# Two shifted norms of a two-block network: sums of squares in two parts, first slab tile by tile, second slab's weights split ahead of the root, one modulation pair moved

## The diff under test

Four things are done. (1) `squares` of "mix" and "ffn2" is split: tiles 0 and 1 (sums of the first six squared tiles) are added before the pair's `ada_sums`, tiles 6 and 7 (the last residual) behind it at "mix" and between its two halves at "ffn2". (2) Where the first slab after a norm waits for tiles one by one, TensorE takes both column blocks of a tile before the next tile. (3) The high parts of the second slab behind each norm (`z` 0 at "mix", `f2` 0 of the second column at "ffn2") are made by ScalarE ahead of the root, and the low part of its first half by VectorE ahead of the reciprocal; at "mix" the ScalarE copies stand in front of `row_out(12)`. (4) The pair 13 of the modulation is loaded, right behind pair 12, and summed at "mix" instead of inside the mixer; `warm` goes from 4 to 2 there and from 4 to 3 at "ffn2", and the turning of pair 16 moves behind the first slabs of the second SwiGLU.

```diff
@@ -214,6 +214,8 @@
                 plan.group("mod", ups[i - 2])
+            if name == "f2" and i == 0:
+                plan.group("mod", 16)
         for g in range(4):
@@ -233,6 +235,8 @@
     ffn("f1", A["w_ffn1_up"][0], A["w_ffn1_down"][0])
+    plan.ada(13)
+    plan.group("mod", 13)
     for kind, key in FIRST + FILL:
@@ -255,7 +259,6 @@
     plan.ada(16)
-    plan.group("mod", 16)
     ffn("f2", A["w_ffn2_up"][0], A["w_ffn2_down"][0])
@@ -284,7 +287,7 @@
 PAIRED = ("f1", "f1d", "f2", "f2d", "m0", "m1")
-APART = (4, 5, 6, 7, 8, 9, 10, 11, 12, 16, 17)
+APART = (4, 5, 6, 7, 8, 9, 10, 11, 12, 13, 16, 17)
 
@@ -307,7 +310,7 @@
                 + [(k, j) for k in ("gb", "b") for j in range(2)] + [("gb", 2), ("gb", 3)]
-                + [("ga", j) for j in range(4)] + [("ya", 0), ("ya", 1)], {10: 13, 13: 14, 16: 15})
+                + [("ga", j) for j in range(4)] + [("ya", 0), ("ya", 1)], {13: 14, 16: 15})
 TAPS = (("gb", 0), ("gb", 1))
@@ -380,6 +383,7 @@
         arow += [at(f"arow{2 + i}", [P, 512], F32, big + 24 * KB + 2112 * i) for i in range(2)]
+        arow.append(at("arow4", [P, 512], F32, big + 82 * KB))
         mt2 = at("mt2", [P, 2, S], F32, big + 84 * KB)
@@ -457,7 +461,7 @@
         def row_at(p):
-            return arow[p % 2 + (2 if 13 <= p < 16 else 0)]
+            return arow[4 if p == 13 else p % 2 + (2 if p in (14, 15) else 0)]
 
@@ -645,9 +649,9 @@
 
-            def ada_sums(p):
-                b = open_bank("ada", p)
-                for a in range(2):
+            def ada_sums(p, halves=(0, 1)):
+                b = open_bank("ada", p) if 0 in halves else plan.bank("ada", p)[0]
+                for a in halves:
                     r = arrived(pe, ("ada", 2 * p + a))
@@ -673,25 +677,25 @@
                     pe.wait_ge(sem, count)
-                for m in range(2):
-                    for kt in ks:
-                        if m == 0 and h:
-                            pe.wait_ge(sem, count - (ks.stop - 1 - kt))
-                        if m == 0 and ready and kt % ready[2] == 0:
-                            pe.wait_ge(ready[0], ready[1] + (k0 + kt) // ready[2] + 1)
-                        x, y = (w[i][:, kt - ks.start, m * P:(m + 1) * P] for w in (w_hi, w_lo))
-                        z = hl(k0 + kt)
-                        if b >= 10:
-                            o = bank(b - 10 + m)
-                            pe.matmul(two(b - 10 + m), x, z, start=(first and kt == ks.start), stop=False,
-                                      skip_group_check=True)
-                            mm = pe.matmul(o[:, 0:S], y, z[:, 0, :], start=False, stop=(last and kt == ks.stop - 1),
-                                           skip_group_check=True)
-                            continue
-                        for q, (a, c) in enumerate(((x, 0), (x, 1), (y, 0))):
-                            mm = pe.matmul(bank(b)[:, m * S:(m + 1) * S], a, z[c] if type(z) is tuple else z[:, c, :],
-                                           start=(first and m == 0 and kt == ks.start and q == 0),
-                                           stop=(last and kt == ks.stop - 1 and q == 2), skip_group_check=True)
+                by_tile = ready and ready[2] == 1
+                for m, kt in [(m, kt) for kt in ks for m in range(2)] if by_tile else [(m, kt) for m in range(2) for kt in ks]:
+                    if m == 0 and h:
+                        pe.wait_ge(sem, count - (ks.stop - 1 - kt))
+                    if m == 0 and ready and kt % ready[2] == 0:
+                        pe.wait_ge(ready[0], ready[1] + (k0 + kt) // ready[2] + 1)
+                    x, y = (w[i][:, kt - ks.start, m * P:(m + 1) * P] for w in (w_hi, w_lo))
+                    z = hl(k0 + kt)
+                    if b >= 10:
+                        o = bank(b - 10 + m)
+                        pe.matmul(two(b - 10 + m), x, z, start=(first and kt == ks.start), stop=False,
+                                  skip_group_check=True)
+                        mm = pe.matmul(o[:, 0:S], y, z[:, 0, :], start=False, stop=(last and kt == ks.stop - 1),
+                                       skip_group_check=True)
+                        continue
+                    for q, (a, c) in enumerate(((x, 0), (x, 1), (y, 0))):
+                        mm = pe.matmul(bank(b)[:, m * S:(m + 1) * S], a, z[c] if type(z) is tuple else z[:, c, :],
+                                       start=(first and m == 0 and kt == ks.start and q == 0),
+                                       stop=(last and kt == ks.stop - 1 and q == 2), skip_group_check=True)
                 mm.then_inc(halves_done, 1)
@@ -710,11 +714,12 @@
 
-            def squares(norm):
+            def squares(norm, tiles=(0, 1, 6, 7)):
 
                 v = NORMS.index(norm)
-                pe.wait_ge(s("sum_ready"), v + 1)
-                for k in (0, 1) if norm in LATE[:-1] else (0, 1, 6, 7):
+                if 0 in tiles:
+                    pe.wait_ge(s("sum_ready"), v + 1)
+                for k in (0, 1) if norm in LATE[:-1] else tiles:
                     if k == 6:
@@ -728,7 +733,8 @@
                                        skip_group_check=True)
-                mm.then_inc(s("ss_ready"), 1)
+                if 6 in tiles:
+                    mm.then_inc(s("ss_ready"), 1)
 
@@ -738,15 +744,19 @@
                         mod_sums(ups[i - 2])
+                    if name == "f2" and i == 0:
+                        mod_sums(16)
                 for g in range(4):
...
                         mod_sums(mods[g])
+                    if g == 3 and then not in LATE:
+                        squares(then, (0, 1))
                     if g in downs:
...
                 if then not in LATE:
-                    squares(then)
+                    squares(then, (6, 7))
                 if 4 in mods:
@@ -756,11 +766,10 @@
                 if pair:
-                    ada_sums(pair)
-                if then and then not in LATE:
-                    squares(then)
-                if pair:
-                    mod_sums(pair)
+                    squares(then, (0, 1))
+                    ada_sums(pair, (0,))
+                    squares(then, (6, 7))
+                    ada_sums(pair, (1,))
 
@@ -839,7 +848,9 @@
                         gate_sums()
-                for b, key in ((5, ("ada", 12)), (6, ("mod", 12))):
+                    if i == 9:
+                        mod_sums(13)
+                for b, key in ((5, ("ada", 13)), (6, ("mod", 13))):
                     pe.wait_ge(bank_free[b], plan.bank(*key)[1] + 1)
@@ -1262,9 +1273,10 @@
             ffn("f1", "ffn1", "mix")
-            warm(4)
+            ada_sums(13)
+            warm(2)
             mixer()
-            warm(4)
+            warm(3)
             ffn("f2", "ffn2", "attn")
@@ -1322,7 +1334,11 @@
                     return
+                if name == "ffn2":
+                    row_out(16)
                 shifted(name)
+                if name == "mix":
+                    row_out(13)
 
@@ -1365,7 +1381,8 @@
                     a, b = (name, i, 0), (name, i, 1)
-                    ahead(plan.slab[a])
+                    if a != ("f2", 0, 0):
+                        ahead(plan.slab[a])
                     if i:
@@ -1383,6 +1400,9 @@
                             fresh(then, (name + "d", g - 1), g - 1)
+                if then == "mix":
+                    split_hi(plan.slab[FIRST[0]] + 1, 0)
+                    split_hi(plan.slab[FIRST[0]] + 1, 1)
                 if 3 in downs:
@@ -1486,12 +1506,14 @@
                     n = plan.slab[(kind, key)]
-                    split_hi(n + 1, 0)
+                    if (kind, key) != FIRST[0]:
+                        split_hi(n + 1, 0)
                     if before:
...
                     yield
-                    split_hi(n + 1, 1)
+                    if (kind, key) != FIRST[0]:
+                        split_hi(n + 1, 1)
                     if kind == "ya":
@@ -1551,7 +1573,7 @@
                     ahead(plan.slab[("wo", j)])
-                row_out(16)
+                ahead(plan.slab[("f2", 0, 0)])
 
@@ -1956,6 +1978,7 @@
                 g = gains(name)
+                ahead(plan.slab[FIRST[0] if name == "mix" else ("f2", 0, 0)])
                 root(name)
@@ -2009,7 +2032,6 @@
                     norm(norm_name)
-                    mod_out(16)
 
@@ -2033,6 +2056,8 @@
                         mod_out(ups[i - 2])
+                    if name == "f2" and i == 1:
+                        mod_out(16)
                 mid_low(10)
@@ -2148,7 +2173,8 @@
                         continue
-                    ahead(plan.slab[(kind, key)])
+                    if (kind, key) != FIRST[0]:
+                        ahead(plan.slab[(kind, key)])
                     if before:
@@ -2198,6 +2224,8 @@
                         decay_logits(0)
+                    if i == 12:
+                        mod_out(13)
                 dve.memset(cv[:, :, 0:1], 0.0)
```

## What the kernel has to compute

```python
mod = c_act @ w_ada[l] + b_ada[l]
sh1, sc1, g1, sh2, sc2, g2, sh3, sc3, g3 = jnp.split(mod, N_MOD, axis=-1)
u = _modulate(_rmsnorm(h, norm_ffn1[l]), sh1, sc1)
h = h + 0.5 * g1 * _swiglu(u, w_ffn1_up[l], w_ffn1_down[l])
u = _modulate(_rmsnorm(h, norm_mix[l]), sh2, sc2)      # the norm "mix"
h = h + g2 * _hybrid_mixer(u, w_in[l], ...)
u = _modulate(_rmsnorm(h, norm_ffn2[l]), sh3, sc3)     # the norm "ffn2"
h = h + 0.5 * g3 * _swiglu(u, w_ffn2_up[l], w_ffn2_down[l])
...
_rmsnorm(x, w):  x * rsqrt(mean(x * x) + EPS) * w
_modulate(x, shift, scale):  x * (1 + scale) + shift
```

## Baseline

| | |
|---|---|
| measured, median of 3 | 1469.93 us (1468.62 to 1470.07) |
| the profiled execution's own time | 1464.99 us |
| span of the profile | 1463.2 us |
| PE (TensorE) busy | 1384.2 us, 95% |
| DVE (VectorE) busy | 907.1 us, 62% |
| ACT (ScalarE) busy | 714.3 us, 49% |
| POOL (GpSimd) busy | 727.1 us, 50% |
| chain that ended last | PE 78%, DVE 14%, ACT 5%, issue 2%, DMA 1% |
| moved from HBM | 253.75 MB read, 175 GB/s over the span |

### One profiled run, no edit

The page is one execution under the profiler, slowest core; times in us unless marked ns, Lnnn a source line. Parts: engine busy times, 40 slices in busy tenths (PEclk is TensorE's granted clock), DMA queues, the critical chain, the costliest instruction groups (busy, mean ns, idle before and its releaser), DMA issues.

```text
span 1463.2 us, 28277 instructions
## 1 busy us (share of the span) xinstructions
PE 1384.2 (95%) x11775; PEld 1251.9 (86%) x11775; DVE 907.1 (62%) x1348; ACT 714.3 (49%) x1143; POOL 727.1 (50%) x805
## 2 busy tenths in 40 slices
PE   6999999899998998999999899889999999999998
PEld 3788887888978887978888789778899999888998
DVE  3888635686977357667554577667743585676533
ACT  2555533674544334445555546545543466555442
POOL 0777643443332232647656443337665544566653
PEclk9999999999999999999999999999999999999999
DMA  9888696643344433457555643435555543455560
GB/s 336 287 272 266 202 321 227 124 151 102 106 158 149 129 115 116 158 189 231 195 180 178 209 144 120 141 107 181 188 194 195 173 130 131 155 188 182 195 196 35
DMA packets 234445, 258.19 MB, mean 176 GB/s; under 512 B 8457, under 2 KB 211663, under 8 KB 234319
## 3 DMA queue, kind: packets, MB, share of 16 engines
q1 hardware_dynamic: 230272, 252.35, 52.6%
q10 hardware_dynamic: 4047, 4.04, 1.4%
HBM read 253.75 MB, written 2.62 MB: 175 GB/s over the span
## 4 chain that ended last, share of the span: by engine, by line
PE 78%; DVE 14%; ACT 5%; issue 2%; DMA 1%; POOL 0%; DVEq 0%; SPq 0%; ACTq 0%
PE ps L692 33%; PE ps L686 22%; PE ps L688 11%; DVE w_lo L1877 3%; PE ps L931 2%; PE ps L653 1%; ACT w_hi L1290 1%; DVE arow L1902 1%; PE ps L726 1%; PE ps L975 1%; PE ps L665 1%; DVE mt L2124 1%; DMA raw<-in_w_ada 1%; DVE sil L2124 1%; PE ps L998 1%
## 5 line engine op out<-in xcount | busy, mean ns | idle before, releaser
L635 POOL TENSOR_TENSOR w_lo<-raw,w_hi 128x256 fp32r<-128x256 f32 x800 | 726.6, 938 | 718.4 <-ACT w_hi L1290 718.3
L1290 ACT CAST w_hi<-raw 128x1024 fp32r<-128x1024 f32 (+1 forms) x408 | 412.3, 1047 | 180.7 <-PE ps L692 115.9
L686 PE MATMUL ps<-u_hl,w_hi 128*128 128x512 f32 x1216 | 428.4, 396 | 10.0 <-DVE w_lo L1877 4.7
L692 PE MATMUL ps<-u_hl,w_hi 128*128 128x256 f32 x1856 | 355.4, 292 | 11.8 <-POOL w_lo L635 3.8
L1877 DVE TENSOR_TENSOR w_lo<-raw,w_hi 128x1024 fp32r<-128x1024 f32 x204 | 277.2, 1359 | 137.0 <-ACT w_hi L1290 135.7
L688 PE MATMUL ps<-u_hl,w_lo 128*128 128x256 f32 x1216 | 340.3, 280 | 0.0
L692 PEld LDWEIGHTS ps<-u_hl,w_hi 128*128 128x128 f32 x1856 | 295.1, 196 | 25.8 <-issue 10.0
L686 PEld LDWEIGHTS ps<-u_hl,w_hi 128*128 128x128 f32 x1216 | 228.4, 188 | 67.2 <-issue 14.0
L692 PE MATMUL ps<-u_hl,w_lo 128*128 128x256 f32 x928 | 265.7, 286 | 0.0
L688 PEld LDWEIGHTS ps<-u_hl,w_lo 128*128 128x128 f32 x1216 | 230.1, 189 | 0.3 <-issue 0.2
L692 PE MATMUL ps<-mid_hl,w_hi 128*128 128x256 f32 x1024 | 182.6, 282 | 0.0
(11 more groups left out here) (370 smaller groups left out, 1559.7 us busy)
## 6 DMA issues: line engine op xcount, KB each, us to landing
raw<-in_mlp_w SPq DMA_DIRECT2D x64, 1024.0 KB, 5.2
raw<-in_w_ffn_up SPq DMA_DIRECT2D x44, 1024.0 KB, 5.0
raw<-in_w_ada SPq DMA_DIRECT2D x36, 1024.0 KB, 5.5
raw<-in_w_in SPq DMA_DIRECT2D x30, 1024.0 KB, 5.4
raw<-in_w_ffn_down SPq DMA_DIRECT2D x16, 1024.0 KB, 5.2
raw<-in_attn_w_in SPq DMA_DIRECT2D x12, 1024.0 KB, 5.0
raw<-in_mlstm_w_in SPq DMA_DIRECT2D x12, 1024.0 KB, 5.1
raw<-in_w_ffn_down SPq DMA_DIRECT2D x8, 768.0 KB, 4.5
```

The costliest lines, as they stand in the source:

```text
L635: pool.tensor_tensor(w_lo[half][:, kt, :], src[:, kt, :], w_hi[half][:, kt, :].bitcast(F32), ALU.subtract).then_inc(low_ready(n, h)[0], 1)
L686: pe.matmul(two(b - 10 + m), x, z, start=(first and kt == ks.start), stop=False, skip_group_check=True)
L692: mm = pe.matmul(bank(b)[:, m * S:(m + 1) * S], a, z[c] if type(z) is tuple else z[:, c, :], start=(first and m == 0 and kt == ks.start an ...
L1290: act.copy(w_hi[t % HALVES][:, 0:k, :], src).then_inc(hi_ready, 1)
```

## Expected

TensorE was taken to bound the kernel, waiting at both norms for the chain squares, root, reciprocal, tiles. Terms -2.3 + 2.2 - 1.9 = -2.0 us from 1469.9 gave 1467.9 us, range 1462.5 to 1473.5.

## Timing with the edit

Change in run time: -0.43%.

The changed kernel takes 1463.57 us, median of 9 runs (1458.14 to 1465.88), against 1468.62 us for the kernel before in its own 9 runs. The ratio is 0.9957, 95% interval 0.9938 to 0.9976: faster by 0.43%, about 6.3 us of 1468.6 (3.5 to 9.1 by the bounds). I had forecast 1467.9 us, 2 us of gain.

The account below looks back on a forecast made before the run.

Parts of the forecast that it names:

- pair 13's leaving the fill: In the mixer's fill: pair 13's sums move to the norm "mix", 1.92 us saved.
- The root at "mix" held back by the load of z 0: At "mix": ScalarE splits late-loaded z 0 first; root moves from 245.81 to about 251.5 us, TensorE idles over 5 us.
- The loss there put at 2.2 us: At "mix": first slab starts near 259 instead of 250 us, gates near 270.4 instead of 268.22; loss 2.2 us.
- The norm "ffn2" put at 2.3 us saved: At "ffn2": earlier root, tile order and no 1.22 us wait, less about 0.95 us for pair 16's turn; 2.3 us saved.
- The way to the other side, a loss not caught up: Root's 5.7 us delay reaches the gates, fill hides pair 13's saving: 1473.3 us; slower by over 0.2% had chance 0.23.

## Review

### Why the prediction was wrong: the largest gain came from PSUM banks that it did not price

**The main cause.** The kernel is faster mainly because modulation pair 13 no longer takes turns in the two PSUM banks of the mixer's slabs. Moving that pair alone made the kernel 0.44% faster (ratio 0.9956, interval 0.9943 to 0.9969), as much as the whole change (0.9957, 0.9938 to 0.9976); moving it but letting one-column matmuls take its old banks left 0.9990 (0.9974 to 1.0005). In the kernel before, the turn of pair 13 shifted the alternation of banks by one, so the next slab got the bank of the slab just before it. TensorE waited 2.41 us for ScalarE to load a table and empty that bank, and then ran at a lower clock (granted clock 0.50 from 458 to 462 us): the piece of work that takes 5.93 us (454.87 to 460.80, with pair 13 alone moved) at the full clock took 7.95 us (458.12 to 466.07). Turn 1.03, wait 2.41 and slow matmuls 2.02 us make 5.46 us in one place. In Perfetto Trace Analysis, section Optimization Strategy, the Trainium skill says that gaps that repeat on the engine that should be saturated can mean too little PSUM for the next tile. This trace agrees in kind: TensorE waited 2.41 us for a bank here and 2.74 us for one behind the next pair's turn, at 493.95 us. But the first wait went without a third bank for the slabs: they keep their two, and pair 13 has banks 5 and 6. By the traces the norm "ffn2" adds 2.1 us to the gain, and the norm "mix" takes 5.1 us away.

**Step that failed: pair 13's leaving the fill was put at 1.9 us.** The prediction priced only the sums, 1.92 us, and went past the line of the diff that gives pair 13 banks of its own. Measured: 6.5 us by the ratio of the kernel in which it alone moved. In the traces the sums themselves gave only 0.8 us, as TensorE then waited 0.77 us for VectorE a little later; the rest was turn, wait and slow matmuls behind the turn, which the prediction did not contain. With 6.5 in place of 1.9 the forecast's own sum would be -6.6 us, where -6.3 was measured. That nearness is in part luck, since the loss at the norm "mix" was mis-sized too (below).

**The root at "mix" held back by the load of z 0, the second slab's weights: right.** The prediction said that ScalarE would wait for the load behind pair 13's, take the root about 5.7 us late, leave TensorE idle over 5 us and let the clock fall. In the trace ScalarE waited 11.26 us for the load, TensorE 5.99 us for pair 12's row, and the granted clock was 0.52 over the next 7.9 us. The root was 5.9 us later, 254.19 against 245.81 us less the 2.5 us that this execution was late. The Trainium skill, in TensorE: Matmul & The Clock Gate, Part 1, has the clock gate follow how busy the engine has been, with half rate after idling. The trace agrees, with 0.81 over the idle stretch and 0.52 after it. With pair 13 loaded in the mixer as before, and the rest of the change kept, ScalarE's copies ended at 241.58 us, and the gates (the small matmuls behind the first two slabs of the mixer) started 6.0 us sooner than in the kernel before, counted from the end of the first SwiGLU (4.4 us from 300 us on).

**The loss there put at 2.2 us: too small.** It was 3.5 us at the gates, and 5.1 us from 300 to 430 us, because one more stretch at a lower clock followed the gates: behind a wait of 2.02 us four matmuls took 3.52 us that took 1.99 us in the kernel before, behind a wait of 2.04 us. The first slab started at 262.18 us, 2.5 of it this execution's lateness, so at 259.7 us where 259 had been forecast; the two slabs then took 12.0 us to the gates (262.18 to 274.2), not 11.4.

**The norm "ffn2" put at 2.3 us saved: right.** The kernel with this norm alone changed measured a ratio of 0.9988 (0.9972 to 1.0003), 1.8 us, and every trace with that part gains 2.0 to 2.1 us there. The pieces: the root (the square root of the norm, on ScalarE) came 3.12 us after the end of the mixer's last slab instead of 3.89, a gain of 0.8 where 1.0 was forecast. The low half of the next weights, put in front of the reciprocal, gave part of that back: the reciprocal began 0.5 us after the root was done, at 635.97, where it had begun 0.1 us after. From the first matmul of the first slab to that of the second it is 6.22 us instead of 8.65, tile order and the missing 1.22 us wait together.

**The way to the other side, a loss not caught up, did in part happen.** The prediction had named, as its strongest way to be wrong, that the root's delay reaches the gates whole and pair 13's saving is hidden, for 1473.3 us. Of the root's delay of 5.9 us 3.5 us reached the gates, but the fill did not hide pair 13's saving. In the one pair of traces, counted from equal starts, the full change gains 2.4 us by 660 us of the span (5.1 lost at "mix", 5.1 gained in the fill, 2.1 at "ffn2", 0.3 between them) and 3.4 us by the end. That is just under what the ratio allows (3.5 to 9.1 us). Where the timed executions gain the other 3 us or so stays open. Taking the early split of z 0 out of the change gained 5 us at the gates and 4.5 us by the end of the mixer, yet the measured ratio hardly moved (0.9954); how much of it reaches the end stays open, as the intervals are 0.3% wide and more.

### What to carry to other kernels

When a side job shares rotating PSUM banks with the main stream, write down the list of banks in order: one extra turn makes the next group reuse the bank that was filled last, and double buffering is gone for that step. It costs time where that bank is emptied late, as behind the turns of pairs 13 and 14 here, and not behind that of pair 15. One such wait, 2.74 us, is still in the changed kernel; taking it out was not tried. A preparation put ahead of a root or a norm must be checked against when its load can be issued, slot by slot; with the same two copies the stage behind the norm came 4.4 us sooner or 5.1 us later than before, depending on two loads that stood in front. And price what moving a job removes from its old place by the waits behind it: 1.92 us of sums gave 0.8 us, and a turn of 1.03 us gave 5.46 us.

### What the runs showed of the hardware that was not expected

Waits of little over 2 us went with a fall of the granted clock, in some places and not in others. In the kernel before, TensorE ran 24 matmuls of one column (1.84 and 1.03 us, which count as busy in the profile), then waited 2.41 us, and the granted clock was 0.50 from 458 to 462 us. The matmuls lost 2.02 us by it, nearly as much as the wait itself. With the turn's one-column matmuls and the wait gone, and the 16 others still there, it stayed at 1.00. But of two equal waits behind the gates, 2.04 us in the kernel before and 2.02 us in the changed kernel, only the second was followed by matmuls at the slow pace (3.52 against 1.99 us). What decides between them was not looked for.

In the last MLP the same matmuls run at one of two paces. Groups by line in the window 1290 to 1400 us (busy us, mean ns): the kernel before, the changed kernel, and the kernel with pair 13 alone moved:

```profile
L686 PE MATMUL ps<-u_hl,w_hi 128*128 128x512 f32 x206 | 71.5, 391 | 0.0
```

```profile
L690 PE MATMUL ps<-u_hl,w_hi 128*128 128x512 f32 x205 | 71.1, 391 | 0.0
```

```profile
L689 PE MATMUL ps<-u_hl,w_hi 128*128 128x512 f32 x194 | 68.6, 399 | 0.0
```

The granted clock is 1.00 in all three, none has a wait, and the code of this stage is the same. The slower pace costs 2 us over this MLP. It does not follow the change: the two kernels compared have the faster pace, the five made for the experiments the slower one (391 against 399 ns). Its cause was not looked for; it is one reason why spans of single traces can't be compared at their ends, and why the stages were.
